# The experts' weight chunks split by ScalarE and VectorE alone, with a per-tile epilogue and deeper weight buffers

**Trace summary.** The page is one execution under the profiler, slowest core; times in us unless marked ns, Lnnn a source line. Parts: engine busy times, 40 slices in busy tenths (PEclk is TensorE's granted clock), DMA queues, the critical chain, the costliest instruction groups (busy, mean ns, idle before and its releaser), DMA issues.

```text
span 2626.3 us, 30840 instructions
## 1 busy us (share of the span) xinstructions
PE 2235.0 (85%) x9820; PEld 1678.6 (64%) x9821; DVE 1853.3 (71%) x1909; ACT 1190.2 (45%) x1393; POOL 918.3 (35%) x419
## 2 busy tenths in 40 slices
PE   5699999989958899889888899889999889898840
PEld 2466566654436688668666787668877678787630
DVE  1166655664457777987898877877777877878866
ACT  0023332321114655655666655665555665555630
POOL 0211112200243433444345334443344443434434
PEclk9799999988968999889988999899999999999975
DMA  9101112132435776886887866787677787767848
GB/s 348 48 9 49 48 58 73 45 114 89 160 104 208 262 243 240 284 279 233 298 284 280 303 231 248 262 283 246 230 241 249 267 290 240 267 228 253 285 160 297
DMA packets 253913, 547.31 MB, mean 208 GB/s; under 512 B 17084, under 2 KB 17388, under 8 KB 252728
## 3 DMA queue, kind: packets, MB, share of 16 engines
q1 hardware_dynamic: 231512, 478.89, 52.5%
q0 software_dynamic: 15200, 42.83, 4.9%
q10 hardware_dynamic: 7168, 25.17, 2.5%
HBM read 504.84 MB, written 42.00 MB: 208 GB/s over the span
## 4 chain that ended last, share of the span: by engine, by line
PE 50%; DVE 21%; issue 16%; ACT 5%; DMA 4%; POOL 2%; DVEq 1%; SPq 0%; ACTq 0%; POOLq 0%
PE pj L2034 7%; DVE w_lo L1495 7%; PE pj L2035 7%; PE pj L2036 7%; PE pj L1690 6%; DMA rows<-rows_dram,slot_main 2%; ACT w_hi L937 2%; PE gb L2039 2%; PE gb L2040 2%; PE sa L2039 2%; PE sa L2040 2%; PE s_b L2040 2%; PE s_b L2039 2%; PE pj L1852 2%; PE pj L1670 1%
## 5 line engine op out<-in xcount | busy, mean ns | idle before, releaser
L713 POOL TENSOR_TENSOR w_lo<-raw,w_hi 128x2048 fp32r<-128x2048 f32 x128 | 616.7, 4818 | 991.0 <-ACT w_hi L937 991.0
L937 ACT CAST w_hi<-raw 128x2048 fp32r<-128x2048 f32 x384 | 730.1, 1912 | 175.0 <-PE sa L2040 51.6
L1495 DVE TENSOR_TENSOR w_lo<-raw,w_hi 128x2048 fp32r<-128x2048 f32 x256 | 592.2, 2319 | 134.7 <-ACT w_hi L937 134.7
L2034 PE MATMUL pj<-w_hi,xT 128*128 128x512 f32 x1024 | 411.8, 402 | 0.0
L2035 PE MATMUL pj<-w_hi,xT 128*128 128x512 f32 x1024 | 410.5, 401 | 0.0
L2036 PE MATMUL pj<-w_lo,xT 128*128 128x512 f32 x1024 | 410.0, 400 | 0.0
L2034 PE MATMUL pj<-w_hi,actT 128*128 128x512 f32 x512 | 216.2, 422 | 28.7 <-DVE arT L1554 28.7
L2035 PEld LDWEIGHTS pj<-w_hi,xT 128*128 128x128 f32 x1024 | 200.4, 196 | 43.8
L2034 PEld LDWEIGHTS pj<-w_hi,xT 128*128 128x128 f32 x1024 | 200.7, 196 | 42.2
L2036 PEld LDWEIGHTS pj<-w_lo,xT 128*128 128x128 f32 x1024 | 199.5, 195 | 43.2
L1547 DVE SCALAR_TENSOR_TENSOR av_sb<-u_sb,sg_sb 128x1024 f32<-128x1024 f32 x64 | 221.0, 3454 | 2.2
(11 more groups left out here) (323 smaller groups left out, 3641.3 us busy)
## 6 DMA issues: line engine op xcount, KB each, us to landing
raw<-in_w_gate SPq DMA_DIRECT2D x128, 1024.0 KB, 5.5
raw<-in_w_up SPq DMA_DIRECT2D x128, 1024.0 KB, 5.2
raw<-in_w_down SPq DMA_DIRECT2D x128, 1024.0 KB, 7.9
rows_dram<-y_out ACTq DMA_DIRECT2D x32, 512.0 KB, 6.0
ada_late<-in_w_ada SPq DMA_DIRECT2D x7, 2048.0 KB
ada<-in_w_ada SPq DMA_DIRECT2D x5, 2048.0 KB
w_in_sb<-in_w_in SPq DMA_DIRECT2D x1, 9280.0 KB, 29.4
rows_dram<-y_out ACTq DMA_DIRECT2D x32, 256.0 KB, 6.8
```

The lines of the kernel that those rows point to most:

```text
L713: nc.gpsimd.tensor_tensor(w_lo[ci % NHL][:], raw[ci % NRAW][:], w_hi[ci % NHL][:].bitcast(F32), ALU.subtract).then_inc(lo_pool, 1)
L937: nc.scalar.copy(w_hi[ci % NHL][:], raw[ci % NRAW][:]).then_inc(hi_ready, 1)
L1495: nc.vector.tensor_tensor(w_lo[ci % NHL][:], raw[ci % NRAW][:], w_hi[ci % NHL][:].bitcast(F32), ALU.subtract).then_inc(lo_dve, 1)
L2034: nc.tensor.matmul(main[:], moved[:, k, 0, :], hi, start=False, stop=False)
```

**Starting point.**

| What | Value |
|---|---|
| Time before, median of 3 (lowest, highest) | 2625.54 us (2621.51, 2627.14) |
| The profiled execution, its time and its span | 2628.04 us, 2626.3 us |
| Busy over the span: PE, DVE, ACT, POOL | 2235.0, 1853.3, 1190.2, 918.3 us |
| Busy in 1300 to 1700 us, inside the experts: PE, DVE, ACT, POOL | 353.8, 335.7, 244.8, 173.0 of 400 us |
| Granted TensorE clock and traffic there | 0.94, 271 GB/s (DMA share 0.78) |
| POOL w_lo (L713) | 128 executions, 616.7 us, 4818 ns each |
| Matmuls into bank gb with xrT (L2039), 16 in each heavy block | 192, in the window 860 to 2520 us |

**Task.**

```python
def expert_block(args):
    tok, e = args
    xb = xt[tok]                                   # up to 128 tokens
    g = xb @ w_gate[e] + b_gate[e]                 # w_gate, w_up, w_down: [32, 1024, 1024] float32
    u = xb @ w_up[e] + b_up[e]
    g = jnp.minimum(g, SWIGLU_LIMIT)
    u = jnp.clip(u, -SWIGLU_LIMIT, SWIGLU_LIMIT)
    act = g * jax.nn.sigmoid(SWIGLU_ALPHA * g) * (u + 1.0)
    return act @ w_down[e] + b_down[e]

yb = lax.map(expert_block, (slot_tok.reshape(n_blocks, EXPERT_BLOCK), block_expert))
y = jnp.zeros((T, D), jnp.float32).at[slot_tok].add(yb.reshape(P, D) * slot_w[:, None])
```

**Change tried.** The chunks' low parts are all made by VectorE, in the order of the chunks, and GpSimd keeps only the gathers. The low part of a chunk is written over the place of its raw chunk, so 12 places hold raw or low chunks and 6 hold high ones (before: 6 raw, 4 high, 4 low). The transfer of a chunk waits until the chunk twelve before it has been multiplied, the cast until the chunk six before it has been. The epilogue works on the main tile (128 x 512) and the rest (64 x 512) separately, clips in the accumulator banks and reads them there, without copies in g_sb and u_sb; the lower half of the rest is added by one more matmul per bank in a heavy block (sum_rest), not by VectorE. ScalarE makes the expert's bias selector (select). The order of the steps in each engine's stream is new: the transposition of the rest of the next tokens comes before chunk 9, and the others before chunk 10. Some small buffers are shared to make room, and the first casts are made before the slots are known.

```diff
@@ -67,20 +67,20 @@
 WCOLS = 512
 KH = KT // 2
-NRAW, NHL = 6, 4
-LEAD = 3
+NW, NHI = 12, 6
+EARLY_HI = 4
 GATE, UP, DOWN = 0, 1, 2
 ORDER = ((GATE, 0, 0), (GATE, 0, 1), (UP, 0, 0), (UP, 0, 1), (GATE, 1, 0), (GATE, 1, 1), (UP, 1, 0), (UP, 1, 1),
          (DOWN, 0, 0), (DOWN, 1, 0), (DOWN, 0, 1), (DOWN, 1, 1))
 NCH = len(ORDER)
 BLOCK_END = tuple(max(i for i, o in enumerate(ORDER) if o[:2] == p) + 1
                   for p in ((GATE, 0), (UP, 0), (GATE, 1), (UP, 1), (DOWN, 0), (DOWN, 1)))
-POOL_CHUNKS = (1, 7, 9, 11)
...
         start_d = ExitStack()
         b_raw = sb(start_d, "b_raw", [P, 3, WCOLS])
         start_d.close()
-        w_hi, w_lo = [[sb(part_d, f"{n}{i}", [P, KH, WCOLS], F32R) for i in reversed(range(NHL))][::-1]
-                      for n in ("w_hi", "w_lo")]
-        raw = [sb(part_d, f"raw{i}", [P, KH, WCOLS]) for i in range(NRAW)]
+        w_hi = [sb(part_d, f"w_hi{i}", [P, KH, WCOLS], F32R) for i in range(NHI - 2, -1, -1)][::-1] + [hi_late]
+        raw_d = ExitStack()
+        raw = [sb(raw_d, f"raw{i}", [P, KH, WCOLS]) for i in range(NW // 2 - 1, -1, -1)][::-1] + raw_late[::-1]
+        raw_d.close()
...
                 which, blk, kh = ORDER[ci]
-                s = ci % NRAW
...
+                s, before = ci % NHI, ci // NHI
+                wait(sp, w_loaded[s], (b * 2 + before) * 16)
+                if not isinstance(b, int):
+                    apart(sp)
+                    sp.wait_ge(chunk_done, b * NCH + ci - NW + 1)
+                    apart(sp)
                 src = w_of[which]
                 src = src[bass.ds(e, 1)].rearrange("a (k p) n -> p (a k) n", p=P)
-                sp.dma_start(raw[s][:], src[:, kh * KH:(kh + 1) * KH, blk * WCOLS:(blk + 1) * WCOLS]
...
+                sp.dma_start(raw[ci][:], src[:, kh * KH:(kh + 1) * KH, blk * WCOLS:(blk + 1) * WCOLS]
+                             ).then_inc(w_loaded[s], 16)
...
@@ -708,12 +710,7 @@
                 pool.nop()
             with pool.Fori(0, n_blocks) as b:
                 load_ids(b + 1)
-                for i, ci in enumerate(POOL_CHUNKS):
...
+                gather(b + 1)
...
@@ -927,42 +924,58 @@
             exp_top(NT - 1)
+            def high_part(b, ci):
+                act.wait_ge(w_loaded[ci % NHI], (b * 2 + ci // NHI) * 16 + 16)
+                if ci >= NHI or not isinstance(b, int):
+                    act.wait_ge(chunk_done, b * NCH + ci - NHI + 1)
+                nc.scalar.copy(w_hi[ci % NHI][:], raw[ci][:]).then_inc(hi_ready, 1)
+            for ci in range(EARLY_HI):
+                high_part(0, ci)
             act.wait_ge(slots_ready, 2)
-            def high_part(b, ci):
...
             def x_high(b, q):
                 act.wait_ge(xt_filled, b * 3 + q + 1)
-                if q < 2:
-                    nc.scalar.copy(xT[:, q * KH:(q + 1) * KH, 0, :],
-                                   (pj0, gb)[q][:].rearrange("p (k t) -> p k t", t=P)).then_inc(xt_hi, 1)
+                if q == 0:
+                    nc.scalar.copy(xrT[:, :, 0, :], tr0[:].rearrange("p (k t) -> p k t", t=CAP2)).then_inc(xt_hi, 1)
                 else:
-                    nc.scalar.copy(xrT[:, :, 0, :], tr0[:].rearrange("p (k t) -> p k t", t=CAP2)).then_inc(xt_hi, 1)
-
-            def fold_rest(b, i):
+                    nc.scalar.copy(xT[:, (q - 1) * KH:q * KH, 0, :],
+                                   (pj0, gb)[q - 1][:].rearrange("p (k t) -> p k t", t=P)).then_inc(xt_hi, 1)
+            def copy_rest(b, i):
                 act.wait_ge(chunk_done, b * NCH + BLOCK_END[i])
-                wait(act, unfolded, b * 6 + i - 1)
...
+                wait(act, rest_done, b * 4 + i - 1)
+                nc.scalar.copy(fold[CAP2:P, i % 2, :], (gb, sa, s_b)[i % 3][CAP2:P, :]).then_inc(rest_copied, 1)
+            def copy_down(b, blk):
+                act.wait_ge(chunk_done, b * NCH + BLOCK_END[4 + blk])
+                wait(act, y_rest, b * 2)
+                nc.scalar.copy(fold_down[0:CAP2, blk, :], (sa, s_b)[blk][CAP2:P, :]).then_inc(down_copied, 1)
+            def sigmoid_main(b, blk):
+                act.wait_ge(g_main, b * 2 + blk + 1)
+                wait(act, av_main, b * 2 + blk)
+                nc.scalar.activation(sg_sb[:, 0, :], (pj0, pj2)[blk][:], ACT.Sigmoid, scale=ALPHA).then_inc(sig_main, 1)
+            def sigmoid_rest(b, blk):
+                act.wait_ge(g_rest, b * 2 + blk + 1)
+                wait(act, av_rest, b * 2 + blk)
+                nc.scalar.activation(sg_sb[0:CAP2, 1, :], (gb, s_b)[blk][0:CAP2, :], ACT.Sigmoid,
+                                     scale=ALPHA).then_inc(sig_rest, 1)
             def act_high(b, blk, rest):
                 if rest:
                     act.wait_ge(at_rest, b * 2 + blk + 1)
                     nc.scalar.copy(arT[:, blk * KH:(blk + 1) * KH, 0, :],
-                                   tr1[:, 0:KH * CAP2].rearrange("p (k t) -> p k t", t=CAP2)).then_inc(act_hi, 1)
+                                   tr1[:, blk * KH * CAP2:(blk + 1) * KH * CAP2].rearrange("p (k t) -> p k t", t=CAP2)
+                                   ).then_inc(act_hi, 1)
                 else:
                     act.wait_ge(at_main, b * 2 + blk + 1)
                     nc.scalar.copy(actT[:, blk * KH:(blk + 1) * KH, 0, :],
...
@@ -972,56 +985,67 @@
                 act.wait_ge(chunk_done, b * NCH + BLOCK_END[4 + blk])
...
+                e = 0 if isinstance(b, int) else act.value_load(expert_of[0:1, bass.ds(b, 1)], min_val=0, max_val=NE - 1)
+                nc.scalar.copy(sel[:, :, 0:P + CAP2],
+                               pick[:, :, bass.ds(e, 1)].broadcast_to([P, 2, P + CAP2])).then_inc(sel_ready, 1)
             n_blocks = act.value_load(blocks[0:1, 0:1], min_val=NE, max_val=NE + MAXOV)
             def first_part(b, before=None):
                 if before is not None:
-                    fold_rest(before, 5)
+                    copy_down(before, 1)
                     take_y(before, 1)
-                high_part(b, 3)
-                high_part(b, 4)
+                high_part(b, 5)
                 if before is not None:
                     store_rows(before)
-                fold_rest(b, 0)
-                high_part(b, 5)
-                sigmoid(b, 0)
                 high_part(b, 6)
-                fold_rest(b, 1)
+                sigmoid_main(b, 0)
+                copy_rest(b, 0)
                 high_part(b, 7)
+                sigmoid_rest(b, 0)
                 high_part(b, 8)
+                copy_rest(b, 1)
+                high_part(b, 9)
+                high_part(b, 10)
                 act_high(b, 0, False)
-                fold_rest(b, 2)
-                high_part(b, 9)
+                sigmoid_main(b, 1)
+                copy_rest(b, 2)
+                high_part(b, 11)
+            def last_part(b, then, more):
                 act_high(b, 0, True)
-                sigmoid(b, 1)
...
+                sigmoid_rest(b, 1)
                 if more:
                     high_part(then, 0)
-                act_high(b, 1, False)
...
+                copy_rest(b, 3)
                 if more:
                     high_part(then, 1)
-                fold_rest(b, 4)
-                take_y(b, 0)
+                x_high(then, 0)
+                act_high(b, 1, False)
+                x_high(then, 1)
+                act_high(b, 1, True)
                 x_high(then, 2)
                 if more:
                     high_part(then, 2)
+                    select(then)
+                    high_part(then, 3)
+                copy_down(b, 0)
+                take_y(b, 0)
+                if more:
+                    high_part(then, 4)
             def store_rows(b):
                 act.wait_ge(y_main, b * 2 + 2)
-                act.wait_ge(unfolded, b * 6 + 6)
-                act.dma_start(rows_dram[bass.ds(b * CAP, P), :], y_out[:, 0, :]).then_inc(rows_stored, 16)
-                act.dma_start(rows_dram[bass.ds(b * CAP + P, CAP2), :], y_out[0:CAP2, 1, :]).then_inc(rows_stored, 16)
+                act.wait_ge(y_rest, b * 2 + 2)
+                act.dma_start(rows_dram[bass.ds(b * CAP, P), :], y_out[:]).then_inc(rows_stored, 16)
+                act.dma_start(rows_dram[bass.ds(b * CAP + P, CAP2), :], rest_io[CAP2:P, :]).then_inc(rows_stored, 16)
             further = act.value_load(blocks[0:1, 1:2], min_val=0, max_val=MAXOV)
...
-                high_part(0, ci)
             act.wait_ge(bias_loaded, 12 * 16)
             nc.scalar.copy(bias_hl[:], b_raw[:]).then_inc(bias_high, 1)
+            act.wait_ge(pick_ready, 1)
+            select(0)
             for q in range(3):
                 x_high(0, q)
             act.wait_ge(bias_ready, 1)
+            high_part(0, EARLY_HI)
             first_part(0)
...
-                if ci in POOL_CHUNKS:
-                    return
                 dve.wait_ge(hi_ready, b * NCH + ci + 1)
-                nc.vector.tensor_tensor(w_lo[ci % NHL][:], raw[ci % NRAW][:], w_hi[ci % NHL][:].bitcast(F32),
```

(215 more changed lines are left out.)

159 lines of the change are left out of this document (40 added, 119 removed).

**Estimate beforehand.** Heavy blocks were taken as bound by TensorE, light ones by VectorE and its waits for ScalarE's casts. Light blocks +60 us, heavy +12, earlier first casts about -5: together +67, giving 2690 us, range 2600 to 2735.

**Outcome.** The edit cost 5.7% of the run time.

The changed kernel takes 2774.56 us (median; 2772.54 to 2776.22), 1.0571 times the 2625.1 us of the kernel before (the median of four runs here; 95% interval 1.0552 to 1.0589): slower by 149.5 us. The forecast was 2690 us, with a range up to 2735.

A forecast was written before the change was run, and what follows sets the result against it.

The forecast's parts named there:

- Where the time would go: Light blocks, where TensorE waits for VectorE: +3 us in each of 20; 12 heavy blocks have room, about +1 each.
- The four new waits, +10 to +11 us: Per light block, VectorE's next step waits on ScalarE's clip-delayed casts of chunks 7, 8, 11 and 0, 2 to 3 us each.
- The list of waits: Light block: four new cast waits, +10 to +11 us, replace some 3 us; the 3.9 us wait for last transposed tokens goes.
- The old waits: Light block before the change: some 3 us of VectorE's waits for casts, and 3.9 us for the last transposed tokens.
- VectorE's work, -0.7 us: Light block: subtractions +9.2 us, less 4.4 and up to 2.9 of stretching and about 2.6 of selector and additions; stays near 41.
- Together: Whole kernel: light blocks +60 us, heavy blocks +12, earlier first casts about -5; +67 us in all.
- the heavy blocks: Twelve TensorE-bound blocks with room for VectorE's work; four more matmuls and closer transposes, about +1 us each, +12.
- the earlier start: Start of the kernel: the earlier first casts give back about 5 us.
- The amount of work on VectorE: Light block: four added subtractions, +9.2 us, are offset by what the change removes, so VectorE's work stays near 41 us.
- The strongest way to the other side: Waits hide behind buffered chunks; light blocks fall to VectorE's 43 to 45 us, about 2535 us in all; faster given 0.2.

**Why the prediction was right in its direction and wrong in its size.**

The main cause: the change puts ScalarE and VectorE, both of which run their steps strictly in the order written, into turns. ScalarE casts each chunk of weights to its high part, VectorE subtracts to make the low part, and both also do steps of the epilogue. Four times in a block ScalarE's next cast stands behind a sigmoid that waits for VectorE's clip, and VectorE's next subtraction stands behind that cast. These waits measure 3.21, 2.44, 2.62 and 2.14 us, 10.4 in a light block. With the four casts moved ahead of the sigmoids, and nothing else changed, the kernel took 2574.1 us instead of 2774.6, and light blocks (experts with at most 128 tokens) 46.3 us instead of 57.1. With two of them moved it took 2664.8 us, and light blocks 51.2. The Trainium skill, TensorE: Matmul & The Clock Gate, section Architectural detail: the array is 16× 32×32, not 1× 128×128, says that the queues of ScalarE and VectorE are strict first in, first out; the timeline agrees: VectorE idles until 2232.25 us for a cast, though the sigmoid for the product behind it was done at 2229.67.

Point by point:

- **Where the time would go.** The forecast put the loss into the blocks with at most 128 tokens (light), where TensorE has slack and the exchange between VectorE and ScalarE sets the pace. Right: 18 of those blocks, averaged, grew from 50.1 to 58.0 us, the 12 with more tokens (heavy) between them from 60.4 to 61.2.
- **The four new waits, +10 to +11 us.** Right: 10.4 us.
- **The list of waits, the step that failed.** The forecast let these four be VectorE's only waits and took off the old ones (3 us, and 3.9 before the last transposed tokens), which leaves +3.6 us of waiting. Averaged over 18 light blocks, VectorE's idle time rose from 6.9 to 15.7 us: +8.8. The old waits had the size that the forecast took off, but the list of new ones was too short. In one light block of 57.1 us, 14.5 us are waits: 10.4 in the four, 1.03 and 1.09 before two more subtractions that wait for their casts, of chunks 2 and 6, and 2.0 before the low parts of the second half's activations and of the tokens transposed beside them. In the code behind those 2.0 us is a wait that the forecast passed over: the transposition of that half may start only when the low part of the next tokens' rest, which uses the same bank, is made. TensorE stood there for 138.7 us in all. With that low part made earlier, light blocks fell by only 1.7 us and heavy ones rose by 2.9, and the time did not fall (2780.6 us). So the wait is on the ring of waits that sets the light block, but it is the smaller part.
- **VectorE's work, -0.7 us.** Right: averaged over the 18 light blocks it fell by 0.8 us, from 43.1 to 42.3 (the 41 us of the forecast hold for some of them only).
- **Together.** 3 us were forecast for a light block and 8.0 measured: -0.8 of work and +8.8 of waiting. 18 x 5 us of shortfall is 90 us, about the 85 by which the forecast fell short of the time. There are 19 light and 13 heavy blocks, not 20 and 12: the count of heavy ones was read from a window that leaves out the first. That and the heavy blocks (+1 forecast, +0.9 measured) and the earlier start (-5 forecast, -7.5 measured) weigh little.
- **The amount of work on VectorE.** The forecast held that moving the subtractions is not what costs. In the kernel before that is right, and more than right: with all low parts on VectorE and the old order it took 2599.7 us, 27 less. In the new order the move does cost: with GpSimd's four chunks given back it took 2659.3 us, 115 less. In a light block VectorE then works 3.7 us less and, as it no longer stands behind two of the four casts, waits 2.5 us less. So most of the loss of 149 us comes from the two together: the turns, and all subtractions on the engine that is caught in them. With the casts ahead, GpSimd's help is worth 64 us (2509.6 against 2574.1). So what GpSimd is worth goes from -27 to +115 us with the order around it.
- **The strongest way to the other side,** 2535 us if the waits hid behind the buffered chunks, did not come: a chunk that has landed early does not help when its cast is late. With the casts ahead, 2574.1 us, it came near.

The kernel with GpSimd's four chunks and the new epilogue, buffers and order (2659.3 us) is 33 us slower than the kernel before. The waits are more than that: with the four casts moved ahead as well it took 2509.6 us, 116 less than before. What of this gain the epilogue, the buffers or the rest of the new order bring was not tried.

**What to carry to other kernels.**

When work passes between two engines in a fixed order, lay the two orders side by side: wherever an engine's long step for the other stands behind a short one that waits for the other, they take turns, and the wait is the sum of the short steps and the long one. Put the long step, whose input has long been there, ahead of the short one. In a forecast go through every hand-over of one whole period, bank reuse included; the waits that were not listed (4.1 us in a light block) were most of the error of 5. Judge the help of a third engine only in an order without such waits.

**What the runs showed of the hardware that was not expected.**

GpSimd's subtraction does not slow all of VectorE's work beside it. In the kernel before, the product of two arrays in SBUF stands still until GpSimd is done (timelines of GpSimd and VectorE):

```profile
2072.97 4.69 POOL L713 TENSOR_TENSOR w_lo<-raw,w_hi 128x2048 fp32r<-128x2048 f32 x1 [15.87 <-ACT w_hi L937]
...
2075.19 3.55 DVE L1547 SCALAR_TENSOR_TENSOR av_sb<-u_sb,sg_sb 128x1024 f32<-128x1024 f32 x1
```

GpSimd ends at 2077.66, and the product at 2078.74, 1.08 us later, about the 1.23 us that it takes alone. In the new epilogue the product reads one operand from the accumulator bank. In the kernel after with the casts moved ahead and GpSimd's four chunks given back (2509.6 us) it takes its 0.69 us while GpSimd works, and a subtraction of two arrays in SBUF is the one that is held up:

```profile
1236.74 4.62 POOL L716 TENSOR_TENSOR w_lo<-raw,w_hi 128x2048 fp32r<-128x2048 f32 x1 [2.28 <-ACT w_hi L938]
...
1237.25 0.69 DVE L1557 SCALAR_TENSOR_TENSOR av_sb<-pj,sg_sb 128x512 f32<-128x512 f32 x1
...
1239.78 3.73 DVE L1525 TENSOR_TENSOR w_lo<-raw,w_hi 128x2048 fp32r<-128x2048 f32 x1
```

The subtraction starts at 1239.78, GpSimd ends at 1241.36, and the subtraction 2.15 us later, about the 2.29 us that it takes alone. The Trainium skill, SBUF — State Buffer, section SBUF: two separate sides, describes this as an exclusive lock that an operation of VectorE with two inputs in SBUF and one of GpSimd that reads SBUF take for their whole length, whichever starts first; both readings agree. In the whole of that run the 38 products of the new epilogue that meet a subtraction of GpSimd's take 0.69 us, as the 26 others do. Held up are VectorE's subtractions: the 81 that meet one take 2.90 us on average, the others 2.29.
